# A decoder layer on eight cores: input tiles transposed by DMA, with norm rows, loads and last step rearranged

## The edit

Seventeen of the 18 input tiles are no longer transposed on TensorE and copied by ScalarE: SyncE issues one transposing DMA each, between the loads of x; only the last tile (66 rows) keeps the old way. The buffer of the own tokens is padded, so that the tiles start at aligned columns. The second v groups trail by four tiles, and all four weight units of v are loaded at once. Each norm row has its own semaphore, the eight broadcast matmuls run in one series, their copies are made in pieces, and the two fused steps of the first two tiles come ahead of VectorE's small copies. The residual loads before the output projection are spread over its first units. The second gate/up block of the feed-forward part is loaded into columns that the last pass of the output projection has finished, and the slots' order changes. In the last down product the tile of 64 rows comes first instead of last, the gain step of a tile is made within the next one, and the last tile's norm is made by two fused steps on VectorE. The core of the diff:

```diff
+TX = 1104
+X0 = 14
...
+V_LAG = 4
+
+
+def v_step(t):
+
+
+    items = [(t - V_LAG, 1)] if V_LAG <= t else []
+    if t == 1:
+        items.append((0, 0))
+    if 1 <= t < NLN:
+        items.append((t, 0))
     return items
 
 
-V_ITEMS = v_items()
-
-
-def v_step(t):
-
-    return [n for n, (tile, half) in enumerate(V_ITEMS) if tile + 2 * half == t - 1]
+V_ITEMS = [item for t in range(NLN + V_LAG) for item in v_step(t)]
...
+LAST_ORDER = [8, 0, 1, 2, 3, 4, 5, 6, 7]
+LN2_HALVES = [(0, 1024), (1024, 2048)]
...
-GROWN_ORDER = [3, 4, 2, 0, 1]
+M_AT = 17
+GROWN_ORDER = [2, 0, 3, 4, 1]
...
+    return M_AT if u == U_GROWN else GROWN_ORDER[(u - U_GROWN - 1) % 5]
...
-        arB = sb("arB", [128, KC * TO], BF16)
+        arB = sb("arB", [128, KC * TX], BF16)
...
-        xnT = arB[:].rearrange("p (k t) -> p k t", k=KC)
+        xnT = arB[:].rearrange("p (k t) -> p k t", k=KC)[:, :, X0:X0 + TO]
...
+                return aT[:, 8:16, OC:OC + 512].rearrange("p r (m j c) -> p m r j c", m=2, j=2)
...
-                e.wait_ge(ln_ea.sem, ln_ea.at[t])
+                if t < NLN - 1:
+                    e.wait_ge(ln_x[t % 2], 16 * (t // 2 + 1))
+                else:
+                    e.wait_ge(ln_ea.sem, ln_ea.at[t])
...
-            e.wait_ge(ld_row, 32)
-            for x in range(4):
-                ins = e.matmul(ps[:, 4 + x, :], lhsT=ones[0:1, :], rhs=lnrow[:, 512 * x:512 * (x + 1)], start=True, stop=True)
-            ins.then_inc(bc_t.sem)
-            e.wait_ge(bc_a, 1)
-            for x in range(4, 8):
-                ins = e.matmul(ps[:, x, :], lhsT=ones[0:1, :], rhs=lnrow[:, 512 * x:512 * (x + 1)], start=True, stop=True)
-            ins.then_inc(bc_t.sem)
-            e.wait_ge(ld_vec, 64)
-            e.transpose(out=ps[:, 1, 0:56], in_=vecs[0:56, :], identity=ident[:56, :56]).then_inc(vec_t)
-            e.wait_ge(ld_sc, 16)
-            for j in range(8):
-                ins = e.transpose(out=ps[:, 0, j * 32:(j + 1) * 32], in_=scin[:, j * 128:(j + 1) * 128], identity=ident[:32, :32])
-            ins.then_inc(sct_t)
-            for t in range(NLN + 3):
-                if t < NLN:
+            e.wait_ge(rows_one, 1)
+            e.wait_ge(ld_row, 16)
+            for x in range(8):
+                if x == 4:
+                    e.wait_ge(ld_row2, 16)
+                e.matmul(ps[:, (4 + x) % 8, :], lhsT=one_row, rhs=lnrow[:, 512 * x:512 * (x + 1)], start=True, stop=True).then_inc(bc_t.sem)
+            for t in range(NLN + V_LAG):
+                if t == NLN - 1:
...
+            for x in range(4):
+                e.wait_ge(bc_t.sem, bc_t.at[x])
+                act(lnA[:, 512 * x:512 * (x + 1)], ps[:, 4 + x, :], AF.Copy).then_inc(bc_a)
             ln0_norm(0)
-            e.wait_ge(bc_t.sem, bc_t.at["B"])
-            act(lnB, ps[:, 4:8, :].rearrange("p b c -> p (b c)"), AF.Copy).then_inc(bc_b)
             ln0_norm(1)
-            e.wait_ge(sct_t, 1)
-            act(scT.rearrange("p j s -> p (j s)"), ps[:, 0, 0:256], AF.Copy).then_inc(sct_a)
-            for t in range(NLN + 4):
+            for x in range(4):
+                e.wait_ge(bc_t.sem, bc_t.at[4 + x])
+                act(lnB[:, 512 * x:512 * (x + 1)], ps[:, x, :], AF.Copy).then_inc(bc_b)
...
+            rstd(sm_[0], mv_[0], 128, y_ag, y_lg, y_rs, 8)
...
+            def ln0_weight(t):
                 q, R = t % 4, LN_ROWS[t]
                 if t == 0:
-                    e.wait_ge(bc_a, 1)
+                    e.wait_ge(bc_a, 4)
                 fused(xst[t % 3][:R], xst[t % 3][:R], mv_[q][:R, 0:1], lnA[:R], ALU.subtract, ALU.mult).then_inc(ln_g.sem)
+
+            def ln0_bias(t):
+                q, R = t % 4, LN_ROWS[t]
                 if t == 0:
-                    e.wait_ge(bc_b, 1)
+                    e.wait_ge(bc_b, 4)
                 if t >= 2:
-                    e.wait_ge(ln_T.sem, ln_T.at[t - 2])
+                    e.wait_ge(ln_x[t % 2], 16 * (t // 2))
                 e.wait_ge(ln_rs.sem, ln_rs.at[t])
                 e.wait_ge(ln_g.sem, ln_g.at[t])
                 fused(hb0[t % 2][:R], xst[t % 3][:R], sm_[q][:R, 0:1], lnB[:R], ALU.mult, ALU.add).then_inc(ln_b.sem)
...
+            ln0_weight(0)
+            ln0_weight(1)
+            ln0_bias(0)
+            ln0_bias(1)
...
+                        if i == 2:
+                            ln2_gain(p - 1)
...
-                ln2_gain(8)
+                    e.wait_ge(y_ag.sem, y_ag.at[p])
+                    if p < 8:
+                        scalar(sm_[q][:R, 3:4], mv_[q][:R, 0:1], -1.0, ALU.mult).then_inc(y_mv.sem)
                 e.wait_ge(ld_B, 48)
-                for i, (a0, a1) in enumerate(LN2_PARTS[8]):
+                for a0, a1 in LN2_HALVES:
+                    fused(resid[7][:, a0:a1], resid[7][:, a0:a1], mv_[0][:, 0:1], lnA[:, a0:a1], ALU.subtract, ALU.mult).then_inc(y_g.sem)
...
+                    fused(resid[7][:, a0:a1], resid[7][:, a0:a1], sm_[0][:, 0:1], lnB[:, a0:a1], ALU.mult, ALU.add).then_inc(y_bl.sem)
...
+                    if unit_slot(u) == M_AT:
+                        for i, name in enumerate(("w_gate", "w_up")):
+                            src = mats[name][:, o:o + width].rearrange("(r j p) c -> p r j c", j=2, p=128)
+                            e.wait_ge(wo_fm.sem, wo_fm.at[WO_LAST + 2 * i + 1])
+                            for j in range(2):
+                                e.dma_start(out=unit_view(u)[:, i, :, j, :], in_=src[:, :, j, :]).then_inc(w_ld[unit_slot(u)], 16)
+                        continue
...
-            load_units(0, 2)
+            e.memset(one_row, 1.0).then_inc(rows_one)
+            load_units(0, 4)
...
-            e.wait_ge(ln_g.sem, ln_g.at[1])
-            load_units(2, 4)
...
+            load_units(U_GROWN, U_GROWN + 1)
             e.wait_ge(wo_fm.sem, wo_fm.at[N_WO - 1])
-            load_units(U_GROWN, U_GROWN + 4)
+            load_units(U_GROWN + 1, U_GROWN + 3)
...
+            def turn(t):
+                R, c0 = LN_ROWS[t], V_COLS[t][0]
+                out = xnT_pre[:, :, c0:c0 + R] if t < 9 else xnT[:, :, c0:c0 + R]
+                e.wait_ge(ln_b.sem, ln_b.at[t])
+                e.dma_start_transpose(out=out, in_=hb0[t % 2][:R, :]).then_inc(ln_x[t % 2], 16)
+
             for t in range(NLN):
                 if t >= 3:
-                    e.wait_ge(ln_b.sem, ln_b.at[t - 3])
+                    turn(t - 3)
                 e.dma_start(out=xst[t % 3][:LN_ROWS[t]], in_=xsrc[t]).then_inc(ld_x[t % 3], 16)
+
+            turn(NLN - 3)
+            turn(NLN - 2)
...
-            for t in (4, 5, 6, 8):
+            load_resid(4)
+            for i, t in enumerate((5, 6, 8)):
+                e.wait_ge(wo_fm.sem, wo_fm.at[2 * i])
                 load_resid(t)
```

More of the change, by code:

```diff
@@ L173, in dn_tile @@
 def dn_tile(x, last):
-    if x >= 32:
-        return 2 * (x - 32), 8
-    return (x % 4, x // 4) if last else (x // 8, x % 8)
+    if last:
+        return (2 * x, 8) if x < 2 else ((x - 2) % 4, (x - 2) // 4)
+    return (2 * (x - 32), 8) if x >= 32 else (x // 8, x % 8)
 def columns(n, t):
@@ L263, in unit_slot @@
         return WO_SLOTS[u - U_WO]
-    return 1 if u < U_GROWN else GROWN_ORDER[(u - U_GROWN) % 5]
+    if u < U_GROWN:
+        return 1
+    return M_AT if u == U_GROWN else GROWN_ORDER[(u - U_GROWN - 1) % 5]
 def slot_cells(s):
-    return [2 * s, 2 * s + 1] if s < 3 else [s - 8] if 8 <= s < 14 else [100 + s]
+    if s < 3:
+        return [2 * s, 2 * s + 1]
+    if s == M_AT:
+        return [103, 104]
+    return [s - 8] if 8 <= s < 14 else [100 + s]
 def unit_uses():
@@ L388, in build_nc @@
         lnrow = arC[0:1, 12800:16896]
+        one_row = C2s[0:1].rearrange("p h s -> p (h s)")
         cout = arC[:32, 16384:17408]
@@ L437, in build_nc @@
         ln_xn = sig("ln_xn", range(19)); ln_mo = sig("ln_mo", range(9)); ln_g = sig("ln_g", range(NLN)); ln_b = sig("ln_b", range(NLN))
-        ln_T = sig("ln_T", range(NLN)); ln_ea = sig("ln_ea", range(NLN))
-        w_ld = [sem("w_ld%d" % i) for i in range(17)]
+        ln_T = sig("ln_T", [NLN - 1]); ln_ea = sig("ln_ea", [NLN - 1]); ln_x = [sem("ln_x%d" % i) for i in range(2)]
+        w_ld = [sem("w_ld%d" % i) for i in range(18)]
         pv_fm = sig("pv_fm", range(36)); pv_ev = sig("pv_ev", range(36))
@@ L662, in prev_head @@
                     sums(h, n - 5)
-            e.wait_ge(ld_cst, 16)
-            e.wait_ge(ld_row, 32)
-            for x in range(4):
-                ins = e.matmul(ps[:, 4 + x, :], lhsT=ones[0:1, :], rhs=lnrow[:, 512 * x:512 * (x + 1)], start=True, stop=True)
-            ins.then_inc(bc_t.sem)
-            e.wait_ge(bc_a, 1)
-            for x in range(4, 8):
-                ins = e.matmul(ps[:, x, :], lhsT=ones[0:1, :], rhs=lnrow[:, 512 * x:512 * (x + 1)], start=True, stop=True)
-            ins.then_inc(bc_t.sem)
-            e.wait_ge(ld_vec, 64)
-            e.transpose(out=ps[:, 1, 0:56], in_=vecs[0:56, :], identity=ident[:56, :56]).then_inc(vec_t)
-            e.wait_ge(ld_sc, 16)
-            for j in range(8):
```

(79 more changed lines are left out.)

73 lines of the change are left out of this document (30 added, 43 removed).

## The program it belongs to

```python
D_MODEL, D_FF, ALPHA = 2048, 5632, 2 ** 0.25
xp = _layernorm(jnp.concatenate([meta, x_prompt], axis=1), ln0_g, ln0_b)   # 4 x (16 + 2048) tokens
xs = _layernorm(x_sample, ln0_g, ln0_b)                                    # 128 x 4 tokens
# for both groups:
proj = x @ w_in                                # q, zf, v, g, gate_b, gate_c, xin: 7168 columns
o, S = _gla_chunked(silu(q), k, v, logf, S0)   # per head; then RMSNorm and gate
y_b = gate_b * causal_conv3(gate_c * xin)
mix = jnp.concatenate([o_a, y_b], axis=-1) @ w_o
h = _layernorm(ALPHA * x + mix, ln1_g, ln1_b)
ff = (jax.nn.silu(h @ w_gate) * (h @ w_up)) @ w_down
out = _layernorm(ALPHA * h + ff, ln2_g, ln2_b)
```

## The kernel as it stood

| | before |
|---|---|
| median of 3 runs | 1862.42 us (1861.72 to 1862.43) |
| the profiled execution | 1859.87 us, span 1858.3 us on the slowest core (1844.3 to 1858.3) |
| PE busy | 1760.6 us (95%) |
| DVE busy | 902.2 us (49%) |
| ACT busy | 395.5 us (21%) |
| POOL busy | 230.8 us (12%) |
| chain that ended last | PE 85%, DVE 6%, issue 4%, DMA 3%, ACT 1% |
| DVE busy in 30 to 160 us | 123.56 of 130 us |
| PE busy in 30 to 160 us | 113.76 of 130 us |
| end of DVE's part in the first stage, of PE's | about 162 us, about 190 us |
| PE waits for w_o, first pass of the output projection | 3.7 us |
| PE waits for ACT's copy of the second norm's transposed tiles (L801) | 9.6 us in three waits, the longest 5.1 us |
| PE waits for w_down, last down product (L841) | 9.0 us |
| one 1 MB load of x on SP's queue, issue to landing | median 8.8 us |

### Its profile

How to read it: one execution, slowest core, us unless ns; L and a number is a source line. 1 busy time by engine, 2 the same in 40 slices (tenths; PEclk the granted TensorE clock), 3 DMA queues, 4 the chain that set the end, 5 groups by cost and what they waited for, 6 DMA issues and landing times.

```text
span 1858.3 us, 27929 instructions; the slowest of 8 cores (1844.3 to 1858.3 us)
## 1 busy us (share of the span) xinstructions
PE 1760.6 (95%) x10913; PEld 1002.9 (54%) x10913; DVE 902.2 (49%) x1295; ACT 395.5 (21%) x709; POOL 230.8 (12%) x170
## 2 busy tenths in 40 slices
PE   4899999999999989969999999999999999999984
PEld 2454666666666644446455554555555555656532
DVE  5994355544444487851344545342333424251179
ACT  1444465333333210251000000000000000000023
POOL 1000211111111000034200000000000000000024
PEclk9999999999999999989999999999999999999988
DMA  7730998887778799083749585746363544536213
GB/s 150 190 137 15 100 83 71 76 76 73 70 71 77 116 240 165 2 91 53 118 73 174 98 154 101 164 70 86 51 91 52 85 71 66 88 49 91 51 63 147
DMA packets 286121, 176.56 MB, mean 95 GB/s; under 512 B 142875, under 2 KB 275155, under 8 KB 280981
## 3 DMA queue, kind: packets, MB, share of 16 engines
q0 software_dynamic: 245504, 115.35, 50.9%
q1 hardware_dynamic: 40193, 59.01, 10.3%
q10 hardware_dynamic: 296, 0.41, 0.1%
HBM read 272.14 MB, written 17.97 MB: 156 GB/s over the span
## 4 chain that ended last, share of the span: by engine, by line
PE 85%; DVE 6%; issue 4%; DMA 3%; ACT 1%; DVEq 0%; ACTq 0%; POOL 0%; POOLq 0%
PE ps L717 18%; PE ps L801 18%; PE ps L804 17%; PE ps L841 15%; PE ps L760 5%; PE ps L533 4%; PE ps L696 3%; DVE arC L1158 2%; DMA arB<-w_o 2%; DVE stt L1164 1%; DVE arC L1150 1%; PE ps L647 1%; DMA arA<-w_up 1%; ACT arC L854 0%; DMA slots<-w_down 0%
## 5 line engine op out<-in xcount | busy, mean ns | idle before, releaser
L717 PE MATMUL ps<-arB,slots 128*128 128x363 bf16 (+1 forms) x2304 | 373.1, 318 | 0.0
L1150 DVE TENSOR_TENSOR arA<-misc,ps 128x363 bf16<-128x363 f32 x132 | 70.4, 533 | 547.9 <-ACT misc L854 547.9
L717 PEld LDWEIGHTS ps<-arB,slots 128*128 128x128 bf16 x2304 | 221.6, 98 | 128.2 <-issue 9.1
L854 ACT ACTIVATE misc<-ps 128x363 f32<-128x363 f32 (+4 forms) x151 | 73.0, 483 | 884.1 <-PE ps L804 876.8
L1150 DVE TENSOR_TENSOR arC<-arC,ps 128x512 f32<-128x512 f32 x320 | 218.1, 686 | 74.6 <-PE ps L841 65.6
L841 PE MATMUL ps<-slots,arA 128*128 128x512 bf16 (+1 forms) x1008 | 232.9, 381 | 2.3 <-DVE arC L1150 1.2
L801 PE MATMUL ps<-arB,slots 128*128 128x363 bf16 (+1 forms) x1296 | 216.0, 320 | 9.6 <-ACT arB L854 9.6
L804 PE MATMUL ps<-arB,slots 128*128 128x363 bf16 (+1 forms) x1200 | 197.7, 318 | 0.0
L801 PEld LDWEIGHTS ps<-arB,slots 128*128 128x128 bf16 x1296 | 126.2, 98 | 86.2 <-issue 14.5
L841 PE MATMUL ps<-arA 128*128 128x512 bf16 (+1 forms) x576 | 143.6, 380 | 15.7 <-DMA slots<-w_down 9.0
L841 PEld LDWEIGHTS ps<-slots,arA 128*128 128x128 bf16 (+1 forms) x1008 | 92.3, 99 | 119.7 <-issue 18.1
(11 more groups left out here) (174 smaller groups left out, 1620.1 us busy)
## 6 DMA issues: line engine op xcount, KB each, us to landing
slots<-w_in POOLq DMA_DIRECT2D x55, 512.0 KB, 9.2
arC<-xo SPq DMA_DIRECT2D x16, 1024.0 KB, 8.8
slots<-w_down POOLq DMA_DIRECT2D x14, 1024.0 KB, 9.3
slots<-w_gate POOLq DMA_DIRECT2D x13, 1024.0 KB, 13.8
slots<-w_up POOLq DMA_DIRECT2D x12, 1024.0 KB, 9.5
arA<-w_up POOLq DMA_DIRECT2D x9, 1024.0 KB, 9.6
arC<-xp SPq DMA_DIRECT2D x8, 1024.0 KB, 8.9
arA<-w_gate POOLq DMA_DIRECT2D x8, 1024.0 KB, 14.5
```

Source lines behind the costliest of these rows:

```text
L717: ins = e.matmul(ps[:, own_bank(kind, j, gi), 0:c1 - c0], lhsT=wv[:, k, :], rhs=xnT[:, k, c0:c1], start=(k == 0), stop=(k == KC - 1))
L854: return e.activation(out=out, in_=in_, func=func, bias=bias, scale=scale)
L1150: return e.tensor_tensor(out=out, in0=in0, in1=in1, op=op)
```

## On the chip

Run time went down by 1.0%.

With the change the kernel takes 0.9899 of the time before (95% interval 0.988 to 0.9919): 1843 us in place of 1862.07, so 18.8 us less. The ratio leaves out two of four executions, in which the cores of one die ran at a lower granted clock; the others took 1842.72 and 1843.75 us. The profiled execution is the one of 1842.72 us, with a span of 1840.9 us on the slowest core.

A forecast was written before the change was run, and what follows sets the result against it. The prediction took VectorE and TensorE, almost in step, to bound the first stage, with waits later. Gains of 19, 3, 3 and 4 us sum to 29 of 1862, so 1834 us, range 1822 to 1874.

The forecast's parts named there:

- The VectorE loop some 11 us earlier, the stage 19 us shorter.: First stage: VectorE's loop done near 151 us instead of 162, the stage ending near 171 instead of 190.
- 0.9 us a tile saved on TensorE.: First stage: the change takes each input tile's sixteen transposes, 0.9 us a tile, from TensorE.
- Five v groups behind the last tile.: End of first stage: the last tile's copy and five V groups of 3.5 us follow VectorE's loop, until near 171.
- 3 us at the output projection.: End of the output projection: residual loads no longer crowd the weights (3.7 us of waiting), perhaps 3 us gained.
- 3 of the 7.4 us at the second gate block, since the norm's chain runs at 8 us a tile.: Second gate block: its 7.4 us wait goes, but ScalarE's copies of the norm's transposed tiles still limit; 3 us counted.
- 4 us at the end.: Kernel end: four last VectorE steps of 1.1 us, stretched over 8.96 us beside GpSimd's addition, take half: 4 us gained.
- The way to the other side: First stage: transposes cost DMA engines about the x load, tiles take 10 us or more, kernel 1877 us; slower: chance 0.23.

## Looking back

### Why the prediction was right in its direction and its range, and wrong in its terms

The kernel became 18.8 us faster, 1843 us for the 1834 forecast. The main cause is two gains that have nothing to do with the transposes by DMA. One is the earlier load of the second gate/up block: with that load alone put back, the stretch from first to last gate matmul took 964.0 us for 956.8 in the mean of eight cores, and 962.1 for 957.0 in the mean of the four cores whose granted clock was the same in both (median 0.987), so 5 to 7 us. The other is the earlier norm rows, which alone move the next stage from 191.3 to 180.5 us, of which the rest of the first stage's changes gave 4.3 back. The prediction had both, and with them the direction. That the time lies in the range of 1822 to 1874 owes much to its width: of the 29 us forecast (19 in the first stage, 3 at the output projection, 3 at the gate block, 4 at the end; 1862 less 29 is 1833) the slowest core got 6.9, nothing, 9.6 and 2.8, and that one term came out at three times its size and covered part of the others' shortfall is luck.

- **"The VectorE loop some 11 us earlier, the stage 19 us shorter."** This step failed, at its assumption that a transposing DMA of up to about 7 us fits behind the loop. The stage became 6.5 us shorter (191.3 to 184.8). The head start was there (the second full tile's statistics began at 26.7 us, before the change at 37.3). But the first nine transposes took 9.1 us in the median to land, beside weight loads in the same DMA engines, and one of them 19.7 us, more than the 15 us by which a bias step may trail it. What the step left out besides is SyncE: a transpose held it for up to 9.7 us, and the load of x behind it was issued that much later. VectorE lost about 8 us of the 11 in stalls, its last step ended at 159.3 us and not at 151, and TensorE waited 26.2 us for transposes (core 3). With all tiles on TensorE again VectorE's loop ended at 152.1 us, as forecast, and the stage at 184.7, as with the DMAs. So with the v groups in the changed order the DMAs brought nothing in the sum, though they took 15 us of work from TensorE. With only the later eight tiles by DMA the stage ended at 177.8 us.
- **"0.9 us a tile saved on TensorE."** True per tile. It counts only where TensorE would have had work: 6.9 us came from the eight DMAs after 90 us, and 7.0 us were lost on the nine before. The prediction didn't see that TensorE has idle time among the early tiles in any case (with all tiles on TensorE 8.1 us between its first v group and 65 us).
- **"Five v groups behind the last tile."** There are six behind the last tile's transposes, 21.08 us. The sixth runs while ScalarE copies the last tile, for which the sum from 151 to 171 us had left 2.4 us beside the 17.6, so the miscount is about 1.6 us of the 19. The lag of four, not priced at all, cost 4.2 us together with the early weights, when all tiles went over TensorE.
- **"3 us at the output projection."** None came. The two waits for w_o add up to 5.1 us where they were 4.8 (core 5; on core 3 to 3.7 for 5.0), and the length to the first gate matmul changed by 0.1 us in the mean.
- **"3 of the 7.4 us at the second gate block, since the norm's chain runs at 8 us a tile."** This was mis-sized: the first-to-last gate stretch became 9.6 us shorter on core 5, the slowest before, and 6.1 in the mean. The chain that the third product waits for goes through TensorE's own transposes, queued behind the second product. The stalled product had held the chain up, and both moved together.
- **"4 us at the end."** 2.8 on core 5, 2.2 in the mean. The steps behind the last aggregate fell by 4.7 us, but a gain step of 2.29 us moved ahead of it. The four last steps were not all stretched, as the prediction had it: one took 5.56 us and three 1.2 us each, and it is 3.38 us and 1.27 us now.
- **The way to the other side** (transposes as costly as the x load that shares their queue) named the real mechanism, and with a price that was about right: the packets of a transpose, with half the bytes, took 3.4 us of sixteen DMA engines, those of a 1 MB load of x 2.9 (before the change, core 5, 95 to 125 us: 4.02 MB at 37.4% of 30 us). It did not make the stage longer than before: the two together, 6.3 us a tile, fit into VectorE's 7.8 us once the weights are in.

The Trainium skill, page "Advanced Engine Details and Errata", section "X-Bar Transpose (TRN2)", says that such DMAs are as fast as regular ones and expects 350 to 400 GB/s. This case's trace does not agree. The load of x, a plain DMA, moved 4.02 MB in 11.2 us of packet time, 358 GB/s. The transpose moved 524,288 bytes in 3.4 us, 156 GB/s, and 178 GB/s behind 95 us, where no weights were loading: half of the plain DMA's rate. The measurement decides.

### What to carry to other kernels

Work that is moved from a compute engine to the DMA queues is paid there, and it is worth it only in stretches where the queues have room: the same transposing DMA brought its full 0.9 us a tile after the weights had landed, and cost the stage about as much in sum while they were loading. Price the DMA engines' time per stretch, next to the loads that share the queue, before the compute engine's saving is counted. When a wait is removed, look at what stood behind it in the same engine's order: if the next wait's producer is queued there as well, the whole of the wait comes back and not only the part up to the next wait.

### What the runs showed of the hardware that was not expected

- A transposing DMA of 128x2048 bf16 has 2048 packets of 256 bytes (32768 of them for the sixteen full tiles, of 33392 more packets on SyncE's queue), and they take 30 ns each beside weight loads and 23 ns without: 3.8 and 2.9 us of all sixteen DMA engines.
- It also holds SyncE: 1.8 to 3.9 us each where the queues are free of weights, 5.6 us in the median and up to 9.7 where they are not, against 0.6 to 1.2 us for most loads of x. What stands behind it in SyncE's program is issued that much later.
- After a wait of some us TensorE's next product can be slow. Sixteen gate matmuls took 5.01 us behind a wait of 7.0 us and 4.81 behind 5.1 (with the second gate block late), 5.01 behind 4.2 (with the whole change), at a granted clock of 0.50 to 0.54, about the lower of its two levels (1.2 GHz). Behind a wait of 2.2 us they took 2.63 us in one kernel and 3.85 in the other, and 2.63 us without a wait, at a clock of 1.00 (2.4 GHz; all on core 3). In 35 to 50 us of the kernel after it was busy for 6.0 of 15 us, and its granted clock was 0.66, so part of that stretch was at the lower level; before the change it was busy for 9.0 us there and the clock stayed at 1.00.
- A VectorE step that meets an addition of GpSimd can take as long as the rest of that addition: of four equal fused steps of 128x1024 the first took 3.38 us and ended 1.1 us behind the addition, the others took 1.27 us each (end of the kernel after, core 3). Before the change the first of four steps of 64x1024 took 5.56 us, the others 1.2.
